# Moving the square sums of LayerNorm from GpSimd to VectorE, its mean to ScalarE, and normalising two channel groups per operation

**Trace summary.** One profiled execution on the slowest core, in us unless ns is written; L12 is line 12 of the kernel. 1 busy time (PEld: TensorE's weight loads), 2 busy tenths in 40 slices (PEclk: granted clock), 3 DMA queues, 4 the chain that ended last, 5 costly groups with the idle time before them and its releaser, 6 DMA issues.

```text
span 2495.6 us, 49928 instructions; the slowest of 8 cores (2486.7 to 2495.6 us)
## 1 busy us (share of the span) xinstructions
PE 2386.1 (96%) x15872; PEld 1537.3 (62%) x15872; DVE 1827.9 (73%) x3723; ACT 1313.3 (53%) x2417; POOL 350.0 (14%) x526
## 2 busy tenths in 40 slices
PE   2999998999999999999999999999999999999997
PEld 0556665666666666666665666656666566666665
DVE  4688768986778877887678855787666885588757
ACT  4434545895433564797443333478633333458844
POOL 0110003001201001210311000210021100131011
PEclk9999999999999999999999999999999999999999
DMA  9647864583427773476393745246415274534411
GB/s 258 119 75 156 184 137 74 122 203 61 77 52 136 174 165 77 86 140 116 89 189 78 132 68 94 53 72 97 69 18 102 40 131 68 106 61 80 78 27 69
DMA packets 79439, 257.67 MB, mean 103 GB/s; under 512 B 9040, under 2 KB 21328, under 8 KB 79184
## 3 DMA queue, kind: packets, MB, share of 16 engines
q0 software_dynamic: 46944, 170.41, 40.9%
q1 hardware_dynamic: 32240, 84.07, 10.5%
HBM read 416.39 MB, written 8.46 MB: 170 GB/s over the span
## 4 chain that ended last, share of the span: by engine, by line
PE 68%; DVE 13%; issue 9%; ACT 5%; DMA 2%; SPq 1%; POOL 1%; DVEq 1%; ACTq 0%; POOLq 0%
PE PS L481 68%; DVE segs L926 4%; ACT segs L707 3%; DVE xT L923 2%; DVE big L926 1%; DVE xT L926 1%; SPq L1423 1%; DMA xT<-xs 1%; DMA wsl<-wstream 1%; DVE stat L1032 1%; ACT L707 1%; DVE rows L923 1%; ACT rows L707 1%; DVEq L274 1%; DVE lns L923 1%
## 5 line engine op out<-in xcount | busy, mean ns | idle before, releaser
L481 PE MATMUL PS<-hT,wsl 128*128 128x362 bf16 (+9 forms) x9312 | 1471.0, 312 | 65.0 <-ACT hT L707 48.9
L481 PEld LDWEIGHTS PS<-hT,wsl 128*128 128x128 bf16 x9312 | 904.3, 98 | 542.6 <-issue 82.4
L481 PE MATMUL PS<-big,wsl 128*128 128x298 bf16 (+6 forms) x3264 | 520.9, 311 | 0.0
L481 PEld LDWEIGHTS PS<-big,wsl 128*128 128x128 bf16 x3264 | 319.3, 98 | 164.2 <-issue 0.8
L1365 POOL DMA_DIRECT2D wsl<-wstream x278 | 152.0, 549 | 1316.1 <-PE PS L481 1228.2
L926 DVE SCALAR_TENSOR_TENSOR segs<-segs,vecs_s 128x362 f32<-128x362 f32 (+5 forms) x528 | 305.4, 578 | 36.7 <-ACT segs L707 3.4
L707 ACT ACTIVATE segs<-PS,vecs_s 128x364 f32<-128x364 f32 (+14 forms) x456 | 247.5, 543 | 140.4 <-PE PS L481 117.9
L926 DVE SCALAR_TENSOR_TENSOR big<-PS,vecs_s,segs 128x362 bf16<-128x362 f32 (+13 forms) x444 | 253.9, 578 | 88.8 <-PE PS L481 70.0
L707 ACT ACTIVATE segs<-segs,vecs_s 128x298 f32<-128x298 f32 (+5 forms) x528 | 295.8, 579 | 41.2 <-DVE segs L926 18.4
L707 ACT ACTIVATE segs<-PS,hb 128x362 f32<-128x362 f32 (+6 forms) x288 | 156.4, 550 | 290.7 <-PE PS L481 259.1
L926 DVE SCALAR_TENSOR_TENSOR segs<-segs,PS 128x362 f32<-128x362 f32 (+6 forms) x288 | 148.0, 516 | 152.8 <-PE PS L481 106.8
(11 more groups left out here) (95 smaller groups left out, 1674.7 us busy)
## 6 DMA issues: line engine op xcount, KB each, us to landing
wsl<-wstream POOLq DMA_DIRECT2D x278, 512.0 KB, 8.0
rows<-wada SPq DMA_DIRECT2D x83, 512.0 KB, 6.0
rows<-wstream POOLq DMA_DIRECT2D x46, 512.0 KB, 7.3
big<-wada SPq DMA_DIRECT2D x13, 512.0 KB, 21.3
rows<-xs SPq DMA_DIRECT2D x8, 576.0 KB, 4.3
rows<-wpool SPq DMA_DIRECT2D x8, 512.0 KB, 14.5
xT<-xs SPq DMA_DIRECT2D x2, 1448.0 KB, 32.1
rows<-bv SPq DMA_DIRECT2D x4, 512.0 KB, 7.6
```

The lines of the kernel that those rows point to most:

```text
L481: return p.e.matmul(out, lhsT, rhs, start=start, stop=stop)
```

**Timings so far.**

| what | value |
|---|---|
| median of 3 runs | 2501.26 us |
| profiled execution, time / span | 2497.14 / 2495.6 us |
| TensorE busy | 2386.1 us (96%) |
| VectorE busy | 1827.9 us (73%) |
| ScalarE busy | 1313.3 us (53%) |
| GpSimd busy | 350.0 us (14%) |
| granted TensorE clock, all cores | 0.994 to 0.997 |
| TensorE's idle time before its first matmul | 48.9 us |

**Task.**

```python
for l in range(DEPTH):                                   # 2
    sh1, sc1, gt1, sh2, sc2, gt2 = split(silu(c) @ w_ada[l] + b_ada[l], 6)
    h = x * (1.0 + sc1) + sh1
    zb, zc, zx, zu, zv, zp, zg = split(h @ w_in[l] + b_in[l])
    y_a = (zb * causal_dwconv(zc * zx, conv_a[l])) @ w_a_out[l]
    y_b = spatial_gating(gelu(zu), gelu(zv), ...) @ w_b_out[l]
    y_c = multiscale_pool(zp, w_pool[l], pool_scale[l])
    g_a, g_b, g_c = split(sigmoid(zg), 3)
    merged = g_a * y_a + g_b * y_b + g_c * y_c
    x = layer_norm(ALPHA * x + gt1 * (merged @ w_o[l]), ln1_g[l], ln1_b[l])
    h = x * (1.0 + sc2) + sh2
    up_a, up_g = split(h @ w_up[l] + b_up[l], 2)         # 2816 wide each
    f = gelu(causal_dwconv(up_a, conv_ffn[l]) + conv_ffn_b[l]) * up_g
    x = layer_norm(ALPHA * x + gt2 * (f @ w_down[l]), ln2_g[l], ln2_b[l])
```

**Modification.** The squares of all 24 norms are summed on VectorE. Mean and square of the mean are made on ScalarE, both from the PSUM bank of the first ones matmul. VectorE subtracts the mean and multiplies by the inverse deviation in pairs of channel groups, with the mean and the deviation broadcast over the pair, and ScalarE waits for the pair. The sums stand later in VectorE's order (1.2 and 1.8 us after the projection instead of 0.2 and 0.9 us, the residual staying at 0.1 us), and in the mixing layers the ones matmuls come five matmul groups after the projection instead of four.

```diff
-SQ_ON_VECTOR = (23,)
-ONES_MIX = 4
+SQ_ON_VECTOR = tuple(range(24))
+ONES_MIX = 5
...
-                    b, was = take(("on", num, q), ("mean", num) if q == 0 else ("var", num))
+                    b, was = take(("on", num, q), ("msq", num) if q == 0 else ("var", num))
...
@@ ScalarE, norm
+                yield t + 0.1
+                a.wait_ge("on", num, 0)
+                act(rs, bank("on", num, 0)[:, 0:n], AF.Identity, scale=1.0 / D).then_inc(*log.sig("mean", num))
+                a.wait_ge(squares_on(num), num, 7)
+                act(rq, bank("on", num, 0)[:, 0:n], AF.Square, scale=1.0 / D).then_inc(*log.sig("msq", num))
                 yield t + 2.0
                 a.wait_ge("var", num)
...
-                    yield t + 6.8 + 0.6 * c
+                    yield t + 7.0 + 0.6 * c
...
-                    a.wait_ge("xn", num, c)
+                    a.wait_ge("xn", num, c | 1)
...
@@ VectorE, channel_sums
-                    yield t + 0.2
+                    yield t + 1.2
                     v.wait_ge(out, l, run, j, s)
...
                     if squares_on(num) == "rqv":
-                        yield t + 0.9
+                        yield t + 1.8
                         v.wait_ge("sq", num, j)
...
@@ VectorE, norm
-                yield t + 0.1
-                v.wait_ge("on", num, 0)
-                ts(mean, bank("on", num, 0)[:, 0:n], 1.0 / D, ALU.mult).then_inc(*log.sig("mean", num))
-                yield t + 0.7
-                v.wait_ge("mean", num)
-                v.wait_ge(squares_on(num), num, 7)
-                tt(rstd, mean, mean, ALU.mult).then_inc(*log.sig("msq", num))
...
-                for c in range(8):
+                for c in range(0, 8, 2):
                     yield t + 1.8 + 0.5 * c
-                    x = xT[:, c, lo:hi]
-                    tt(x, x, mean, ALU.subtract).then_inc(*log.sig("sub", num, c))
-                for c in range(8):
+                    x = xT[:, c:c + 2, lo:hi]
+                    v.wait_ge("mean", num)
+                    tt(x, x, mean2, ALU.subtract).then_inc(*log.sig("sub", num, c))
+                for c in range(0, 8, 2):
                     yield t + 6.3 + 0.5 * c
-                    x = xT[:, c, lo:hi]
+                    x = xT[:, c:c + 2, lo:hi]
                     v.wait_ge("sub", num, c)
                     v.wait_ge("rstd", num)
-                    tt(x, x, rstd, ALU.mult).then_inc(*log.sig("xn", num, c))
+                    tt(x, x, rstd2, ALU.mult).then_inc(*log.sig("xn", num, c + 1))
```

More of the change, by code:

```diff
@@ L831, in norm @@
                 rq = norm_bufs(num)[1][:, 0:n]
+                rs = norm_bufs(num)[0][:, 0:n]
                 t = norm_time(num)
+                yield t + 0.1
[3 more added lines that the diff above has]
+                act(rq, bank("on", num, 0)[:, 0:n], AF.Square, scale=1.0 / D).then_inc(*log.sig("msq", num))
                 yield t + 2.0
@@ L1225, in norm @@
             def norm(num):
-                _kind, _l, _run, _s, lo, hi = norm_span(num)
+                kind, _l, _run, _s, lo, hi = norm_span(num)
                 n = hi - lo
@@ L1229, in norm @@
                 mean, rstd = rs[:, 0:n], rq[:, 0:n]
+                mean2 = rs[:, 0:n].rearrange("p (a n) -> p a n", a=1).broadcast_to([128, 2, n])
+                rstd2 = rq[:, 0:n].rearrange("p (a n) -> p a n", a=1).broadcast_to([128, 2, n])
                 t = norm_time(num)
-                yield t + 0.1
-                v.wait_ge("on", num, 0)
-                ts(mean, bank("on", num, 0)[:, 0:n], 1.0 / D, ALU.mult).then_inc(*log.sig("mean", num))
-                yield t + 0.7
-                v.wait_ge("mean", num)
-                v.wait_ge(squares_on(num), num, 7)
-                tt(rstd, mean, mean, ALU.mult).then_inc(*log.sig("msq", num))
                 yield t + 1.3
```

**Predicted.** TensorE was taken as the bound; 7.0 us of waits shrinking to about 3 us, plus 1 us to 2 us from merged branches, gave 5 us to 6 us, from 2501 to 2495 us, range 2483 to 2507 us.

**Effect.** New time over old: 0.9894, so faster.

The changed kernel takes 2472.94 us, the median of four runs (from 2471.76 us), against 2501.86 us for the kernel before in the same comparison; the ratio is 0.9894, with a 95% interval of 0.988 to 0.9907. A few runs were disturbed and long (here 2528.55 and 2855.31 us): the ratios leave them out, and they move the medians given in this document by no more than 1.2 us.

The account below looks back on a forecast made before the run.

Parts of the forecast that it names:

- what bounds the kernel and where: Whole kernel: TensorE, busy 96% of the span, bounds it; only its waits at the twelve mixing-layer norms can change.
- The tail: After the last matmul: hardly changes, because its squares were on VectorE already and its eight ScalarE passes stay.
- VectorE's load: VectorE per norm: 3.6 us of square sums added, about 1.0, 1.0, 1.2 and 0.5 us given back; about as loaded.
- fewer hops: VectorE, each norm: seven hops of 0.17 us saved, since sums come after the next residual, 1.2 us.
- the squares: Ones matmuls of the mixing norms: 7.0 us of waits for GpSimd shrink to about 3 us of waits for VectorE.
- The stretch: VectorE's sums beside GpSimd's squares: 0.73 us against 0.52 us for the same sum; some 1.0 us given back.
- 1 us to 2 us more from merged branches that have fewer norm passes ahead of them: Mixing layers' output projection: TensorE waits 1 us to 2 us less for VectorE's last products, mostly merged branches.
- the later ones matmuls: Mixing norms: sums end some 1 us later, but their ones matmuls come one group, about 1.2 us, later too.
- the mean as a mere set-off: Norms: mean and its square give VectorE back about 1.0 us; ScalarE's chain gets two more operations of about 0.5 us.
- The strongest way to slower: Output projection: VectorE falls behind, ones and merged branches come about 1 us later; twelve norms cost 12 us, 2513 us.

**Why the prediction was wrong.**

The forecast was 2495 us, 6 us faster, from 4 us less waiting at the ones matmuls and 1 us to 2 us less for merged branches. The kernel took 2472.94 us, about 26 us faster. "The four stretches" are the parts of the trace in which a mixing sub-layer ends, cut at the same matmuls in every kernel; they hold all twelve mixing norms.

**Right: what bounds the kernel and where.** TensorE was said to be the bound and the mixing norms the only place where its waits could change. The four stretches in which those norms lie became 24.5 us shorter, and the span 23.6 us. The tail was said to stay: from the last ones matmul to the end the kernel took 12.5 us before (2483.05 to 2495.6) and 12.4 us after (2459.63 to 2472.0).

**Right: VectorE's load.** It was said to stay about as it was, with added square sums against less stretch, fewer hops, the mean and the pairs. In the four stretches VectorE was busy 431.9 us before and 431.2 us after. Part of that is luck, for each term was smaller than said. The squares, moved alone, added 19.1 us there, 1.6 us a norm, where 3.6 us less 1.0 us of stretch were counted. Undone alone, the mean on ScalarE puts 0.8 us a norm back on VectorE (1.0 us forecast), the pairs 0.4 us (0.5 us) and the later places of the sums 0.3 us (1.2 us).

**Right in kind: the squares.** The 7.0 us of waits for GpSimd were said to shrink to about 3 us for VectorE. They went away, and those for VectorE's sums fell from 4.8 us to 3.7 us instead of taking the wait over: 8.1 us less at the ones matmuls, where 4 us were forecast. The stretch was real too. In the first stretch the channel sums beside GpSimd took a median of 673 ns and up to 1008 ns before, and 511 ns after, never over 550 ns. The tile of the norm's sums in that stretch, with least, median and greatest ns, first and last start and forms, before:

```profile
L923 DVE TENSOR_TENSOR lns<-lns,xT x15: 470/673/1008, 374.0 to 430.0; 128x382 f32<-128x382 f32 x5, 128x346 f32<-128x346 f32 x5, 128x298 f32<-128x298 f32 x5
```

The same sums in the same stretch after:

```profile
L929 DVE TENSOR_TENSOR lns<-lns,xT x15: 458/511/550, 375.1 to 428.3; 128x382 f32<-128x382 f32 x5, 128x346 f32<-128x346 f32 x5, 128x298 f32<-128x298 f32 x5
```

The Trainium skill, SBUF — State Buffer, section "SBUF: two separate sides", says that a VectorE operation with two inputs in SBUF and a GpSimd operation that reads SBUF lock each other out of a shared pair of ports. The trace agrees with the direction, by the 673 ns against 511 ns.

**Wrong: what the order does to the merged branches.** The failing step is the term "1 us to 2 us more from merged branches that have fewer norm passes ahead of them". TensorE's wait for merged branches fell by 8.2 us, from 11.2 us to 3.0 us. The forecast added VectorE's microseconds up and took the later ones matmuls only as a set-off against later sums. But VectorE and ScalarE each run one fixed order, and the distance of the ones matmuls sets the places of the norm's operations in both. Before, in five of the eight norms that a next part follows, ScalarE made a gate of the merged branch only after writes that waited for the norm's products; after, in none. With the ones matmuls alone put back from five groups to four, gates stood behind such writes in five of eight again. VectorE's busy time in the stretches stayed at 431.7 us, the wait at the ones even fell, from 3.7 us to 1.5 us, and yet the kernel took 2482.75 us, because the wait for merged branches rose from 2.5 us to 9.7 us (core 1).

**Wrong: the mean as a mere set-off.** Mean and square were counted as 1.0 us of VectorE given to ScalarE, with a risk there. Put back on VectorE they cost 6.5 us in the stretches (2480.74 us), and the wait for merged branches was 7.3 us in place of 2.5 us; they too stand between the ones matmuls and the merged branches. All other operations kept their order there; whether the load or the place of these two does it was not separated. The pairs stand mostly in the same place, but undoing them, with 4.7 us more VectorE time, cost only 1.4 us.

**Left out: the clock.** The forecast had nothing for it. TensorE's busy time for the same matmuls fell by 5.9 us. After some waits its granted clock falls to the lower level, 1.2 GHz. In the stretches this happened three times before (stretch and length, busy times, then granted clock, DMA share and GB/s):

```profile
409.70:413.10 3.40, 3.40 (x16) 2.03 (x15) 2.86 (x8) 2.38 (x3) 0.07 (x1) 0.50 0.68 106
993.30:996.70 3.40, 3.40 (x13) 1.78 (x14) 3.20 (x7) 2.99 (x7) 0.22 (x1) 0.51 0.00 0
2249.40:2252.80 3.40, 3.40 (x12) 1.68 (x12) 3.12 (x8) 2.18 (x6) 0.00 (x0) 0.51 0.87 174
```

and once after:

```profile
407.70:411.10 3.40, 3.40 (x14) 2.06 (x15) 2.81 (x6) 1.09 (x4) 0.22 (x1) 0.50 0.80 139
```

The three came behind waits of 1.33 and 0.71 us, of 2.15 us and of 1.70 us, the one behind a wait of 1.78 us. In that one, eight matmuls of 298 columns take 2.19 us, and 1.18 us a little later (TensorE's timeline).

```profile
406.93 0.74 PE L481 MATMUL PS<-hT,ones_s 128*128 128x346 bf16 x2 [1.78 <-DVE hT L929]
...
408.14 2.19 PE L481 MATMUL PS<-hT,wsl 128*128 128x298 bf16 x8
...
411.61 1.18 PE L481 MATMUL PS<-hT,wsl 128*128 128x298 bf16 x8
```

At half the clock, 3.4 us of matmuls hold the work of 1.7 us, so two falls fewer are, as an estimate from these rows, 3.4 us of the 5.9 us. What the other 2.5 us are stays open.

**The main cause.** At an unchanged VectorE load, the norm's operations stand better in the fixed orders of VectorE and ScalarE, and ScalarE takes a share of them, so that sums and merged branches reach TensorE sooner. TensorE's waits in the four stretches fell from 29.1 us to 10.5 us, 18.6 of the 24.5 us gained: 8.2 us at merged branches, 8.1 us at the ones matmuls, 2.4 us at other VectorE products. The rest is the 5.9 us of busy time, part of it the clock that falls less often after waits. It is not the move of the squares that the change is named after: alone it took 2506.32 us, no gain over the kernel before (from 2498.56 us), and the changed kernel with only the squares back on GpSimd still took 2478.95 us, some 20 us better than before; the share of the move in the bundle is the 5.5 us below. Undone one at a time, in the stretches, the ones distance costs 8.3 us, the order of the sums 8.0 us, the mean on ScalarE 6.5 us, the squares on VectorE 5.5 us and the pairs 1.4 us. That is 29.7 us for a gain of 24.4 us on that core, so the parts overlap, and the squares pay only once the others have made room.

**The strongest way to slower** was that VectorE would fall behind in the output projection and cost 12 us, 2513 us. About half of that came with the squares moved alone: 2506.32 us, with VectorE 19.1 us busier in the stretches and a wait of 16.5 us for merged branches where it was 11.2 us. The other parts of the change prevent it.

**What to carry to other kernels.**

When a nearly full engine feeds the bounding one from a fixed order, do not stop at its load: list which operations stand ahead of each result that the bound waits for, before and after, on every engine that the result passes through. A constant that only seems to place one matmul may place a whole chain behind it. Test a bundle both ways, each part undone and the suspected main part alone, since a part can be worth 5 us in the bundle and gain nothing by itself.

**What the runs showed of the hardware that was not expected.**

Two VectorE passes of 382 columns joined into one of 764 gain little: three joined ones take 2.68 us, 0.89 us each, where three single ones take 1.49 us, 0.50 us each, so a joined pass saves about 0.1 us over two. Back to back, single passes that are listed at 0.51 us start 0.42 us apart (395.23 to 395.65 in the kernel with the old places of the sums), so an added pass costs less than its listed time.
